# Stationary weights in the input projections, and every other FFN output unit in plain fp32, in a decoder trunk on eight cores

## The chip, the cores and the metric

One Trainium2 chip, all 8 cores, each running the same program on its own share of the tokens; the cores don't talk to each other. The time is that of the slowest core, in device microseconds. "Unit" below is one weight block of 128 x 2048 fp32, 1 MB.

## What is computed

A trunk of two layers on 512 prompt tokens and 8 decode tokens, in fp32: mixer, ConvFFN, mixer, ConvFFN, with a LayerNorm after each. Cut to what the change touches:

```
def conv_ffn(x, s_ffn, w_in, w_dw, b_dw, w_out):          # both layers
    u = x @ w_in                                          # 1024 -> 5632
    c, s_ffn = causal_dwconv(u, s_ffn, w_dw, b_dw)        # width 3 over time
    a, g = jnp.split(c, 2, axis=-1)
    return (jax.nn.silu(g) * a) @ w_out, s_ffn            # 2816 -> 1024
def short_conv_mixer(x, s_conv, w_in, w_dw, b_dw, w_out): # layer 1
    gate_b, gate_c, h = jnp.split(x @ w_in, 3, axis=-1)   # 1024 -> 3072
    conv, s_conv = causal_dwconv(gate_c * h, s_conv, w_dw, b_dw)
    return (gate_b * conv) @ w_out, s_conv
x = layer_norm(ALPHA * x + h, ln_g, ln_b)                 # after each of the four
```

Layer 0's mixer is gated linear attention beside retention; the change leaves it alone.

## The kernel before

Each core has a window of 72 tokens (64 of its own, 6 that the convolutions look back on, 2 decode tokens) and reads all the weights, 100 units in one fixed order: 14 of the first mixer's input, 4 of its output, then 33 of the first FFN, 16 of the short convolution, 33 of the second FFN. An "in" unit is 1024 x 256 of an input matrix (8 blocks k of 128 rows), an "out" unit 256 x 1024 of an output matrix. An FFN iteration i projects two in units (a group g, four tiles of 128 features) and, from i = 3 on (LAG), multiplies out unit i - 3; there are 11 groups. The short convolution has 4 groups of three in units and 4 out units (SC_LAG = 2).

Precision: a matmul in fp32r is one pass with short operands, so every unit is split into w_hi (ACT, L898, a copy that rounds) and w_lo (DVE, L1099, the rest), and each product is three matmuls, hi*hi, lo*hi and hi*lo, by `products` (L592, L593, L594). Token matrices are split in the same way (x_hi, x_lo; h_hi, h_lo).

SP issues all weight loads (L495) into 9 raw slots, w_raw and late_raw. A slot is free when PE has used the unit that was in it. The split ones lie in 7 slots for hi and 9 for lo. ACT and DVE each work through a list written out by hand; `split_to` puts the splits of the units some 7 ahead at fixed places in it.

In an FFN the order is: PE, `rows_of`: tokens stationary (72 columns), 256 weight columns moving, result 72 x 512 in PSUM. ACT, `copy_rows` (L1034): to SBUF, with rows that are no token set to zero. PE, `turn` (L841): four transposes of 72 columns, so that features lie on partitions. ACT, `newest` (L1055, L1056): the bias and the newest tap, and the last rows for the state. DVE, `conv` (L1393, L1397): the other two taps. ACT, `gate` (L1060): silu. DVE, `hidden` and `parts_of_h` (L1406, L1412, L1414): product h and its two parts. PE, `project`: h stationary, 512 columns moving, 12 matmuls. A norm (`norm`, `norm_turn`, L815 and L1349 to L1372) lies between the stages; POOL does half a gain (L569), loads the norm's rows and stores the states.

Of the kernel before, what the change touches and what calls it, by code (L numbers as in the profile page):

```python
# [27 lines left out]
P = 128  # L28
# [56 lines left out]
def slots_of(few, many, again):  # L85

    first = U_FFN[0]
    old = [(first + i) % few for i in range(few)]
    late = old[:again] + list(range(few, many)) + old[again:]
    return [n % few for n in range(first)] + [late[(n - first) % many] for n in range(first, N_UNITS)]  # L90

def unit_before(slots, n):

    return next((m for m in range(n - 1, -1, -1) if slots[m] == slots[n]), None)

def turn_of(slots, n):

    return slots[:n + 1].count(slots[n])  # L100

RAW_SLOT, HI_SLOT = slots_of(RING, RING_LATE, 2), slots_of(HI, HI_LATE, HI)

def columns(sizes):
    at, out = 0, {}
    for name, n in sizes:
# [10 lines left out]
                      ("ret_kdec", NV * RH), ("is_row", NV), ("rot_tok", NC * 2 * 64), ("ret_pdec", NC * RH), ("is_prefix", 1), ("is_token", 1)])  # L119

def tables(core):
# [53 lines left out]
    put("is_token", (np.arange(NT) >= (0 if core else HALO))[:, None])  # L176
# [67 lines left out]
def build(nc, x_slots, x_rows, w_low, w_units, gate_up, vecs_in, tabs_in, masks_in, gla_in, ret_in, ln_rows, ret_rows, gla_row,  # L244
# [26 lines left out]
    with ctx:  # L271
# [71 lines left out]
        x_hi, x_lo = sb("x_hi", [P, KD, NT], F32R), sb("x_lo", [P, KD, NT], F32R)  # L343
        h = sb("h", [P, 2, 2, NT])
# [3 lines left out]
        act_g, c_gate = sb("act_g", [P, 2, 2, NT]), sb("c_gate", [P, 2, 2, NT])  # L348
# [3 lines left out]
        u_tok = sb("u_tok", [NT, 4, 512])  # L352
        ln_stats, ln_mean = sb("ln_stats", [NT, 2, 6]), sb("ln_mean", [NT, 2])
        rstd = sb("rstd", [NT, 2])
# [42 lines left out]
        ACCUM, ROWS, TURNED, NORMED = (2, 0), (1, 3), (4, 5), (6, 7)  # L397
        rows_done, rows_copied, turned = sem("rows_done"), sem("rows_copied"), sem("turned")
        h_ready, out_done, x_ready = sem("h_ready"), sem("out_done"), sem("x_ready")
        H_FIRST = {"mix": 0, 0: N_MIXOUT, "sc": N_MIXOUT + NQ, 1: N_MIXOUT + NQ + N_GROUPS}  # L400
        GROUP = {0: 0, "sc": NQ, 1: NQ + N_GROUPS}
        ROW = {0: 0, "sc": NQ, 1: NQ + 2 * N_GROUPS}
        group_of = [g for g in range(NQ)] + [NQ + j // 2 for j in range(2 * N_GROUPS)] + [NQ + N_GROUPS + g for g in range(NQ)]
# [6 lines left out]
        def bank_free(e, g):  # L410

            g -= len(TURNED)
            if g < 0:
                e.wait_ge(sem("f_r_made"), NV)
            elif NQ <= g < NQ + N_GROUPS:
                e.wait_ge(h_ready, H_FIRST["sc"] + g - NQ + 1)
            else:
                l, i = (0, g) if g < NQ else (1, g - NQ - N_GROUPS)
                e.wait_ge(sem("conv_made"), NQ * l + i + 1)
                e.wait_ge(sem("last_made%d" % l), i + 1)  # L420
# [12 lines left out]
        def ffn_used(l, norm):  # L433
            own = []
            for i in range(NQ + LAG):
                if i < NQ:
                    own += [None, (rows_done, ROW[l] + i + 1)]
                if i >= LAG:
                    own.append(None if i + 1 < NQ + LAG else (out_done, 2 * norm + 2))
            return own  # L440

        sc_used = []
        for j in range(N_GROUPS):
            sc_used += [None, (rows_done, ROW["sc"] + 2 * j + 1), (rows_done, ROW["sc"] + 2 * j + 2)] + [None] * (j >= SC_LAG)
# [17 lines left out]
        def wait_split(e, n):  # L462

            e.wait_ge(lo_made, n + 1)
# [47 lines left out]
        def _(e):  # L512
# [47 lines left out]

            e.wait_ge(piece_done, len(pieces))
            load_rows(0)

# [10 lines left out]
            gain_half(1)  # L575
            e.wait_ge(sem("last_made0"), NQ)
            e.dma_start(last0, last[0][:, :, :]).then_inc(sem("stored"), 16)
            load_rows(2)
            gain_half(2)
            e.wait_ge(sem("lastc_made"), N_GROUPS)  # L580
            e.dma_start(last_c, lastc[:, :, :]).then_inc(sem("stored"), 16)
            load_rows(3)
            e.wait_ge(sem("last_made1"), NQ)
# [5 lines left out]
        def _(e):  # L589
# [201 lines left out]

            def mix_out(i):
# [26 lines left out]
            def rows_of(un, r, units, norm, first):  # L819

                if r >= 2:
                    e.wait_ge(rows_copied, r - 1)
                elif r:
                    e.wait_ge(sem("f_r_made"), NV)
                for s in range(units):
                    wait_split(e, un + s)
                    wh, wl = parts(un + s, KD)
# [4 lines left out]
                    mm.then_inc(rows_done if s == units - 1 else unit_used, 1)  # L832

            def turn(g, sources):

                bank_free(e, g)
                n = 0
                for r, tiles in sources:
                    e.wait_ge(rows_copied, r + 1)
                    for t in range(tiles):  # L840
                        mm = e.transpose(ps[:, TURNED[g % 2], n * NT:(n + 1) * NT], u_tok[:, r % 4, t * P:(t + 1) * P], ident[0:NT, 0:NT])  # L841
                        n += 1
                mm.then_inc(turned, 1)

            def ffn(l, norm):
                un = U_FFN[l]
                for i in range(NQ + LAG):
                    if i < NQ:
                        rows_of(un, ROW[l] + i, 2, norm, i == 0)
                        un += 2  # L850
                    if 0 < i <= NQ:
                        turn(GROUP[l] + i - 1, [(ROW[l] + i - 1, 4)])
                    if i >= LAG:
                        e.wait_ge(h_ready, H_FIRST[l] + i - LAG + 1)
                        project(un, h_hi, h_lo, 2 * (i - LAG), NF, norm + 1)
# [6 lines left out]
            for j in range(N_GROUPS + SC_LAG):  # L862
                if j < N_GROUPS:
                    r = ROW["sc"] + 2 * j
                    rows_of(un, r, 2, 1, j == 0)
                    if j:
                        turn(GROUP["sc"] + j - 1, [(r - 2, 4), (r - 1, 2)])
                    rows_of(un + 2, r + 1, 1, 1, False)
                    un += 3
                if j == N_GROUPS - 1:  # L870
                    turn(GROUP["sc"] + j, [(r, 4), (r + 1, 2)])
                if j >= SC_LAG:
                    e.wait_ge(h_ready, H_FIRST["sc"] + j - SC_LAG + 1)
# [6 lines left out]
        def _(e):  # L880
# [10 lines left out]
            def split_to(limit):  # L891

                while at_split[0] < min(limit, N_UNITS):
                    n = at_split[0]
                    at_split[0] += 1
                    e.wait_ge(loaded[RAW_SLOT[n]], 16 * turn_of(RAW_SLOT, n))
# [118 lines left out]
            def norm(n, last_unit):  # L1015
                split_to(last_unit + AHEAD - 3)
                e.wait_ge(sem("ln_var"), n + 1)
                e.activation(rstd[:, 0:1], ln_mean[:, 1:2], ACT.Sqrt, bias=eps[0:NT, :]).then_inc(sem("ln_root"), 1)
# [577 lines left out]
```

## Time and profile before

| | before |
|---|---|
| median of 2 runs | 474.62 us (474.5 to 474.73) |
| profiled execution | 473.86 us |
| its span on the slowest core | 471.8 us |
| spans of the eight cores | 467.6 to 471.8 us |
| mean granted clock, both dies | 0.949 |
| PE busy | 414.7 us, 88% |
| weight loads of PE (PEld) | 363.6 us, 77% |
| DVE busy | 373.2 us, 79% |
| ACT busy | 279.2 us, 59% |
| moved by DMA | 114.69 MB, 243 GB/s |

Busy is the union of an engine's instruction records; PE's overlap (a 128 x 256 matmul has a record of 0.28 us and the next starts 0.12 us later), so the pace has to be read from starts. A weight load of PE is recorded apart, as PEld, and runs under the matmul before it. The clock is the share of TensorE's 2.4 GHz that was granted, 1.00 or 0.50 at any one moment. "A <- B" in waits means that A sat idle until B ended.

### The profile page before, as it was taken

The numbers are of one execution on the slowest core, as the hardware profiler recorded it, in microseconds if no ns is written. First come the engines' busy times: TensorE is split into PE (matmuls) and PEld (weight loads), VectorE is DVE, ScalarE is ACT, GpSimd is POOL, SyncE is SP. The second block draws the span as 40 slices with busy tenths as digits, with TensorE's granted clock in tenths as the row PEclk, the third lists the DMA queues.
The fourth block names the chain that finished last, engine by engine and source line by source line (L and its number), as shares of the span: only waits on it lengthen the run. The fifth ranks groups of instructions, "written<-read, shape, count | busy, mean of one in ns | idle before, by whom it ended". The sixth has DMA issues, their size and how long they took to land. (4 is left out here: it accounts for less than half of the span.)

```text
span 471.8 us, 7563 instructions; the slowest of 8 cores (467.6 to 471.8 us)
## 1 busy us (share of the span) xinstructions
PE 414.7 (88%) x2994; PEld 363.6 (77%) x2994; DVE 373.2 (79%) x661; ACT 279.2 (59%) x346; POOL 36.9 (8%) x44
## 2 busy tenths in 40 slices
PE   1798869899999997999999978699966999999963
PEld 0598769899799975998888864699836999888731
DVE  2558788724095148999999998879999999999985
ACT  3574701113273235698988876467554997897921
POOL 4007000000026001100000000200002000000001
PEclk9889969999799999899999998799997999999988
DMA  7999302211753289999999999999996999999400
GB/s 195 349 318 337 121 0 90 90 36 57 203 192 111 90 225 338 346 293 335 341 341 336 330 344 334 289 313 310 340 340 207 306 322 333 340 344 338 156 10 23
DMA packets 17573, 114.69 MB, mean 243 GB/s; under 512 B 2173, under 2 KB 2437, under 8 KB 4738
## 3 DMA queue, kind: packets, MB, share of 16 engines
q1 hardware_dynamic: 16162, 109.94, 70.8%
q0 software_dynamic: 1376, 4.26, 2.9%
q8 instruction: 24, 0.39, 0.3%
q14 instruction: 11, 0.09, 0.1%
HBM read 112.35 MB, written 1.84 MB: 242 GB/s over the span
## 5 line engine op out<-in xcount | busy, mean ns | idle before, releaser
L1099 DVE TENSOR_TENSOR w_lo<-w_raw,w_hi 128x2048 fp32r<-128x2048 f32 x58 | 131.7, 2302 | 31.6 <-ACT w_hi L898 31.5
L898 ACT ACTIVATE w_hi<-w_raw 128x2048 fp32r<-128x2048 f32 x58 | 108.7, 1913 | 3.8 <-DMA w_raw<-w_units 3.8
L592 PE MATMUL ps<-w_hi,x_hi 128*72 128x256 f32 x320 | 91.2, 285 | 1.3 <-DVE w_lo L1099 0.8
L593 PE MATMUL ps<-w_hi,x_lo 128*72 128x256 f32 x320 | 90.7, 283 | 0.0
L594 PE MATMUL ps<-w_lo,x_hi 128*72 128x256 f32 x312 | 88.6, 284 | 0.0
L592 PE MATMUL ps<-w_hi,xp_hi 128*128 128x256 f32 (+1 forms) x280 | 85.5, 306 | 2.5 <-DVE w_lo L1110 2.3
L593 PE MATMUL ps<-w_hi,xp_lo 128*128 128x256 f32 (+1 forms) x280 | 82.8, 296 | 0.0
L594 PE MATMUL ps<-w_lo,xp_hi 128*128 128x256 f32 (+1 forms) x280 | 82.8, 296 | 0.0
L592 PEld LDWEIGHTS ps<-w_hi,xp_hi 128*128 128x128 f32 (+1 forms) x280 | 54.5, 195 | 5.7 <-DVE w_lo L1110 2.9
L593 PEld LDWEIGHTS ps<-w_hi,xp_lo 128*128 128x128 f32 (+1 forms) x280 | 54.5, 195 | 0.1
L594 PEld LDWEIGHTS ps<-w_lo,xp_hi 128*128 128x128 f32 (+1 forms) x280 | 54.5, 195 | 0.0
L592 PEld LDWEIGHTS ps<-w_hi,x_hi 128*72 128x72 f32 x320 | 46.1, 144 | 2.8 <-DVE w_lo L1099 1.0
L593 PEld LDWEIGHTS ps<-w_hi,x_lo 128*72 128x72 f32 x320 | 46.3, 145 | 1.0
L1099 DVE TENSOR_TENSOR late_lo<-late_raw,w_hi 128x2048 fp32r<-128x2048 f32 x19 | 42.7, 2284 | 3.3 <-ACT w_hi L898 3.3
L594 PEld LDWEIGHTS ps<-w_lo,x_hi 128*72 128x72 f32 x312 | 45.2, 145 | 0.0
L592 PE MATMUL ps<-w_hi,h_hi 128*72 128x512 f32 x80 | 33.3, 416 | 9.2 <-DVE h_lo L1414 7.7
L594 PE MATMUL ps<-late_lo,x_hi 128*72 128x256 f32 x136 | 38.7, 285 | 0.0
L1034 ACT ACTIVATE u_tok<-ps,tabs 72x512 f32<-72x512 f32 (+1 forms) x30 | 19.6, 653 | 30.4 <-PE ps L594 30.4
L898 ACT ACTIVATE w_hi<-late_raw 128x2048 fp32r<-128x2048 f32 x19 | 35.9, 1914 | 2.3 <-DMA late_raw<-w_units 2.3
L592 PE MATMUL ps<-late_hi,x_hi 128*72 128x256 f32 x128 | 36.8, 288 | 0.2 <-DVE x_lo L1372 0.2
L593 PE MATMUL ps<-late_hi,x_lo 128*72 128x256 f32 x128 | 36.6, 286 | 0.0
L593 PE MATMUL ps<-w_hi,h_lo 128*72 128x512 f32 x80 | 32.8, 409 | 0.0
(239 smaller groups left out, 686.1 us busy)
## 6 DMA issues: line engine op xcount, KB each, us to landing
w_raw<-w_units SPq DMA_DIRECT2D x73, 1024.0 KB, 11.8
late_raw<-w_units SPq DMA_DIRECT2D x27, 1024.0 KB, 12.6
rows<-ln_rows POOLq DMA_DIRECT2D x8, 288.0 KB, 11.3
xp_raw<-x_slots SPq DMA_DIRECT2D x4, 512.0 KB, 7.8
tabs<-tabs_in SPq DMA_DIRECT2D x1, 817.0 KB, 19.1
ret_new<-f_r POOLq DMA_DIRECT2D x1, 768.0 KB, 9.6
ss_r<-ret_in SPq DMA_DIRECT2D x1, 512.0 KB, 25.9
vecs<-vecs_in SPq DMA_DIRECT2D x1, 384.0 KB, 25.3
```

What stands on the lines that cost most here:

```text
L592: e.matmul(out, hi, wh, start=start, stop=False)
L593: e.matmul(out, lo, wh, start=False, stop=False)
L594: return e.matmul(out, hi, wl, start=False, stop=stop)
L898: e.activation(lead_of(n), raw(n), ACT.Copy).then_inc(hi_made, 1)
L1034: e.activation(u_tok[:, r % 4, 0:tiles * P], ps[0:NT, ROWS[r % 2], 0:tiles * P], ACT.Copy, scale=tab("is_token", NT)).then_inc(rows_copied, 1)
L1099: e.tensor_tensor(low(n), raw(n), lead_of(n).bitcast(F32), ALU.subtract).then_inc(lo_made, 1)
```

## The change

Three things change in the later stages, from the first FFN on.

First, the input projections. Weights are stationary, 128 columns at a time, and the tokens move: x_hi and x_lo lie side by side in x_parts, so that w_hi meets both in one matmul of 144 columns, and w_lo meets x_hi in one of 72. Features come out on partitions, so `copy_rows`, `turn` and `newest` are gone. PSUM holds two sums per tile, which ACT (`copy_lo`) and DVE (`add_parts`) add into the tile "whole". The newest tap and its bias move from ACT to DVE (`conv`), the last rows to POOL (`newest_of`), the cast to h_hi from DVE to ACT (`lead_of_h`).

Second, PLAIN: out units 0, 2, 4, ... of each FFN (6 of 11, 12 in all) are not split. PE multiplies the raw weights with h in plain fp32 (`project_plain`).

Third, since no copy zeroes the rows that are no token, the norm does it: its scale and its bias row are multiplied by a mask (POOL, `mask_bias`; one small scaling on DVE).

```
-            def rows_of(un, r, units, norm, first):
...
-                        if first and s == 0 and k % 4 == 0:
-                            e.wait_ge(x_ready, 2 * norm + k // 4 + 1)
-                        mm = products(ps[0:NT, ROWS[r % 2], s * UC:(s + 1) * UC], x_hi[:, k, :], x_lo[:, k, :], wh[:, k, :], wl[:, k, :], k == 0, k == KD - 1)
+            def columns_of(un, bank, norm, last_one):
+
+                wait_split(e, un)
+                wh, wl = parts(un, KD)
+                if norm is not None:
+                    e.wait_ge(x_ready, 2 * norm + 2)
+                for f in range(2):
+                    o, c = 2 * f * NT, slice(f * P, (f + 1) * P)
                     for k in range(KD):
+                        e.matmul(ps[:, bank, o:o + 2 * NT], wh[:, k, c], x_parts[:, k, :, :].rearrange("p h w -> p (h w)"), start=k == 0, stop=False, skip_group_check=True)
+                        mm = e.matmul(ps[:, bank, o:o + NT], wl[:, k, c], x_parts[:, k, 0, :], start=False, stop=k == KD - 1, skip_group_check=True)
+                mm.then_inc(u_done if last_one else unit_used, 1)
...
+PLAIN = {n for l in range(DEPTH) for i, n in enumerate(ffn_out_units(l)) if i % 2 == 0}
...
+            def project_plain(un, kk, norm):
+
+                e.wait_ge(loaded[RAW_SLOT[un]], 16 * turn_of(RAW_SLOT, un))
+                w = raw(un).rearrange("p (k c) -> p k c", k=2)
+                for i in range(2):
+                    for f in range(2):
+                        mm = e.matmul(ps[0:NT, ACCUM[i], :], h[:, kk + f, :], w[:, f, i * HALF:(i + 1) * HALF], start=kk + f == 0, stop=kk + f == NF - 1)
...
             def bank_free(e, g):
...
+                if 1 <= g < 3:
                     e.wait_ge(sem("f_r_made"), NV)
...
+                first, share = (0, 3) if g < NQ else (NQ, 2) if g < NQ + N_GROUPS else (NQ + N_GROUPS, 3)
+                if g - first >= share:
+                    e.wait_ge(u_whole, g - share + 1)
...
+            def copy_lo(g, units):
+
+                e.wait_ge(u_done, g + 1)
...
+                e.activation(from_lo[:, g % 2, 0:2 * units, :].rearrange("p (b t) w -> p b t w", t=2), src[:, :, :, 1, :], ACT.Copy).then_inc(sem("lo_copied"), 1)
...
+            def add_parts(g, units):
+
+                e.wait_ge(sem("lo_copied"), g + 1)
+                if g >= 2:
+                    wait_kept(g - 2)
...
+                e.tensor_tensor(dst, src[:, :, :, 0, :], lo, ALU.add).then_inc(u_whole, 1)
+                e.wait_ge(u_whole, g + 1)
...
             def conv(l, i):
                 g = GROUP[l] + i
+                add_parts(g, 2)
...
+                for f in range(4):
+                    ins = e.tensor_scalar(t[:, f, :], b[:, f, :], vec(wl, 2 * NU + 4 * i + f), vec(wl, 3 * NU + 4 * i + f), ALU.mult, ALU.add)
+                link(ins)
```

On PE, at the place where a group of the first FFN ends and an out unit begins, there stood before (late_ are the added slots, u_tok the copied rows, h_hi and h_lo the parts of h):

```order
L593 MATMUL ps<-late_hi,x_lo 72x256
L594 MATMUL ps<-late_lo,x_hi 72x256
L841 MATMUL ps<-tabs,u_tok 128x72 x4
L592 MATMUL ps<-w_hi,h_hi 72x512
L593 MATMUL ps<-w_hi,h_lo 72x512
L594 MATMUL ps<-w_lo,h_hi 72x512
```

and now, at the first out unit, which is a plain one:

```order
L882 MATMUL ps<-x_parts,w_hi 128x144
L883 MATMUL ps<-x_parts,w_lo 128x72
L882 MATMUL ps<-x_parts,w_hi 128x144
L883 MATMUL ps<-x_parts,w_lo 128x72
L840 MATMUL ps<-w_raw,h 72x512 x4
L882 MATMUL ps<-x_parts,w_hi 128x144
L883 MATMUL ps<-x_parts,w_lo 128x72
```

The result's shape has turned from 72 x 256 to 128 x 144 and 128 x 72, the turns are gone, and the out unit has four matmuls instead of twelve. A whole in unit is now 16 of L882 and 16 of L883, where it was 8 of each of L592 to L594.

On DVE, one iteration of the first FFN before:

```order
L1406 TENSOR_TENSOR h<-u,act_g 128x144
L1412 CAST h_hi<-h 128x144
L1414 TENSOR_TENSOR h_lo<-h,h_hi 128x144
L1393 SCALAR_TENSOR_TENSOR u<-ps,vecs,u 128x69 x4
L1394 TENSOR_TENSOR u<-u,past 128x4x2
L1397 SCALAR_TENSOR_TENSOR u<-ps,vecs,u 128x68 x4
L1099 TENSOR_TENSOR late_lo<-late_raw,late_hi 128x2048 x2
```

and now, one with an out unit that is split:

```order
L1464 TENSOR_TENSOR h<-u,act_g 128x144
L1434 TENSOR_TENSOR whole<-ps,from_lo 128x288
L1450 TENSOR_SCALAR u<-whole,vecs 128x72 x4
L1453 SCALAR_TENSOR_TENSOR u<-whole,vecs,u 128x69 x4
L1454 TENSOR_TENSOR u<-u,past 128x4x2
L1457 SCALAR_TENSOR_TENSOR u<-whole,vecs,u 128x68 x4
L1470 TENSOR_TENSOR h_lo<-h,h_hi 128x144
```

The add L1434 and the four scalings L1450 have come in ahead of the taps, the cast has gone, and h_lo stands behind the convolution of the next group instead of ahead of it; in iterations with a plain out unit it is absent.

## Rows read from the trace of the kernel before

**Rows 1.** Page, busy tenths in 40 slices of 11.8 us.
```profile
PE   1798869899999997999999978699966999999963
...
DVE  2558788724095148999999998879999999999985
...
DMA  7999302211753289999999999999996999999400
```

**Rows 2.** Windows: us, PE, PEld, DVE, ACT, POOL busy (count), clock, DMA share, GB/s.
```profile
187.80:293.00 105.20, 98.94 (x700) 85.46 (x701) 102.84 (x178) 85.25 (x112) 1.65 (x3) 0.97 1.00 333
300.60:351.70 51.10, 48.03 (x357) 43.39 (x358) 46.66 (x65) 34.34 (x29) 0.40 (x1) 0.96 0.99 317
359.30:462.70 103.40, 98.16 (x700) 85.38 (x701) 98.39 (x166) 80.77 (x110) 0.97 (x2) 0.97 0.76 252
...
384.10:418.80 34.70, 34.70 (x260) 30.38 (x258) 34.42 (x62) 29.78 (x41) 0.00 (x0) 1.00 1.00 341
```

**Rows 3.** Timeline of PE, first FFN: start, us, engine line op out<-in.
```profile
212.76 0.28 PE L592 MATMUL ps<-w_hi,x_hi 128*72 128x256 f32 x1
...
213.47 0.41 PE L841 MATMUL ps<-tabs,u_tok 72*128 72x72 f32 x4
...
213.96 0.39 PE L593 MATMUL ps<-w_hi,h_lo 128*72 128x512 f32 x1
...
215.82 0.40 PE L592 MATMUL ps<-w_hi,h_hi 128*72 128x512 f32 x1
```

**Rows 4.** Timeline of DVE, one iteration of the first FFN.
```profile
244.52 0.30 DVE L1406 TENSOR_TENSOR h<-u,act_g 128x144 f32<-128x144 f32 x1
...
247.05 2.28 DVE L1099 TENSOR_TENSOR late_lo<-late_raw,late_hi 128x2048 fp32r<-128x2048 f32 x1
...
253.65 0.30 DVE L1406 TENSOR_TENSOR h<-u,act_g 128x144 f32<-128x144 f32 x1
```

**Rows 5.** Timeline of PE just after the first norm.
```profile
189.64 0.41 PE L594 MATMUL ps<-w_lo,x_hi 128*72 128x256 f32 x1
...
191.77 0.41 PE L592 MATMUL ps<-w_hi,x_hi 128*72 128x256 f32 x1
```

**Rows 6.** Waits of the second FFN: us in total, times, longest.
```profile
PE ps L592 <- DVE h_lo L1414: 4.1, 1, 4.1
```

**Rows 7.** Timeline, loads (PEld) and matmuls (PE) of two short pieces.
```profile
25.63 0.52 PEld L634 LDWEIGHTS ps<-a_lr,up 33*128 33x128 f32 x4
...
26.14 1.94 PE L637 MATMUL ps<-up,a_lr 33*128 33x256 f32 x8
...
95.76 0.59 PEld L689 LDWEIGHTS ps<-q_r,k_r 128*72 128x72 f32 x8 [0.17 <-issue]
```

**Rows 8.** Records by line: duration ns min/median/max, first and last start.
```profile
L634 PEld LDWEIGHTS ps<-a_lr,up x4: 182/187/188, 25.6 to 26.0; 33*128 33x128 f32 x4
...
L689 PEld LDWEIGHTS ps<-q_r,k_r x8: 139/145/145, 95.8 to 96.2; 128*72 128x72 f32 x8
...
L711 PEld LDWEIGHTS ps<-v_tok,kg_tok x24: 132/134/136, 95.4 to 116.7; 128*64 128x64 f32 x24
...
L764 PEld LDWEIGHTS ps<-v_last,kr_end x24: 188/192/192, 181.3 to 184.0; 72*128 72x128 f32 x24
...
L637 PE MATMUL ps<-up,a_lr x8: 376/376/425, 26.1 to 27.7; 33*128 33x256 f32 x8
```

**Rows 9.** Timeline at the first norm, PE and DVE.
```profile
187.87 0.31 PE L592 MATMUL ps<-w_hi,x_hi 128*72 128x256 f32 x1 [0.24 <-DVE x_lo L1372]
...
186.18 0.14 DVE L1363 TENSOR_SCALAR rstd<-rstd 72x1 f32<-72x1 f32 x1
...
188.11 0.46 DVE L1372 TENSOR_TENSOR x_lo<-ps,x_hi 128x288 fp32r<-128x288 f32 x1 [0.39 <-ACT x_hi L1026]
```

**Rows 10.** Chain in the short-convolution stage: start, us, what.
```profile
322.79 0.46 DVE u L1429 x2
```

**Rows 11.** Timeline of POOL at the second norm; idle before it in brackets.
```profile
296.99 1.25 POOL L569 TENSOR_TENSOR xn<-xn,rows 72x512 f32<-72x512 f32 x1 [103.92 <-ACT xn L1020]
```

More of the change, by code:

```diff
@@ L82, with ffn_out_units, slots_of @@
 N_UNITS = U_FFN[1] + 3 * NQ
-def slots_of(few, many, again):
-    first = U_FFN[0]
+def ffn_out_units(l):
+    at, out = U_FFN[l], []
+    for i in range(NQ + LAG):
+        if i < NQ:
+            at += 2
+        if i >= LAG:
+            out.append(at)
+            at += 1
+    return out
+PLAIN = {n for l in range(DEPTH) for i, n in enumerate(ffn_out_units(l)) if i % 2 == 0}
+def slots_of(few, many, again, units):
+    first = sum(n < U_FFN[0] for n in units)
     old = [(first + i) % few for i in range(few)]
     late = old[:again] + list(range(few, many)) + old[again:]
-    return [n % few for n in range(first)] + [late[(n - first) % many] for n in range(first, N_UNITS)]
+    return {n: m % few if m < first else late[(m - first) % many] for m, n in enumerate(units)}
 def unit_before(slots, n):
-    return next((m for m in range(n - 1, -1, -1) if slots[m] == slots[n]), None)
+    return next((m for m in range(n - 1, -1, -1) if m in slots and slots[m] == slots[n]), None)
 def turn_of(slots, n):
-    return slots[:n + 1].count(slots[n])
-RAW_SLOT, HI_SLOT = slots_of(RING, RING_LATE, 2), slots_of(HI, HI_LATE, HI)
+    return sum(slots[m] == slots[n] for m in slots if m <= n)
+RAW_SLOT = slots_of(RING, RING_LATE, 2, list(range(N_UNITS)))
+HI_SLOT = slots_of(HI, HI_LATE, HI, [n for n in range(N_UNITS) if n not in PLAIN])
 def columns(sizes):
@@ L462, in wait_split @@
         def wait_split(e, n):
-            e.wait_ge(lo_made, n + 1)
+            if n in PLAIN:
+                e.wait_ge(loaded[RAW_SLOT[n]], 16 * turn_of(RAW_SLOT, n))
+            else:
+                e.wait_ge(lo_made, sum(m <= n for m in HI_SLOT))
         def parts(n, k):
@@ L559, in load_rows, with mask_bias, newest_of @@
                 e.dma_start(rows[:, 1, :], ln_rows[n, 1].partition_broadcast(NT)).then_inc(sem("rows_loaded"), 16)
+            def mask_bias(n):
+                e.wait_ge(sem("rows_loaded"), 32 * (n + 1))
+                e.tensor_scalar(rows[:, 1, :], rows[:, 1, :], tab("live_signs", NT)[:, 0:1], None, ALU.mult).then_inc(sem("rows_live"), 1)
+            def newest_of(l):
+                for i in range(NQ):
+                    g = GROUP[l] + i
+                    e.wait_ge(u_whole, g + 1)
+                    e.tensor_copy(last[l][:, 4 * i:4 * i + 4, :], whole[:, g % 2, 0:4, W - 2:NT]).then_inc(sem("last_made%d" % l), 1)
             e.wait_ge(piece_done, len(pieces))
             load_rows(0)
+            mask_bias(0)
             def gain_half(n):
```

201 lines of the change are left out of this document (96 added, 105 removed).

## The prediction

> **What bounds the kernel now.** I read the page's slices first [rows 1]. From slice 16 (about 177 us) to slice 37 PE, DVE and the DMA engines mostly stand at 8 or 9: none of them is idle for long, so the time goes to whichever has most to do per unit of weights. I then cut the span by the three stages that the change rewrites [rows 2]: the first FFN from the first projection at 187.8 to 293.0 (105.2 us), the short-convolution stage 51.1 us, the second FFN 103.4 us. In the first FFN DVE is busy 102.84 of 105.20 us, PE 98.94, DMA share 1.00 at 333 GB/s. In the quiet middle of the second FFN PE is busy all 34.70 us, which are four iterations of 8.68 us.
>
> One FFN iteration is three units of 1 MB (two "in", one "out"). For each engine, from pace (start to start), not from busy time, since matmuls overlap:
> - PE [rows 3]: a projection matmul of 256 moving columns starts every 0.1185 us (212.76 to the turns at 213.47 are six intervals). 24 of them are 2.84 us a unit. A matmul of 512 columns takes 0.233 us (213.96 to 215.82 are eight intervals, 1.86 us), twelve are 2.80 us. The four turns L841 and one such matmul lie between 213.47 and 213.96, so the turns take 0.49 - 0.23 = 0.26 us, 0.064 each. Sum 2 x 2.84 + 2.80 + 0.26 = 8.74 us, the 8.68 above.
> - DVE [rows 4]: h at 244.52, the next h at 253.65: 9.13 us. h, its two parts and the convolution last until 247.05 (2.53 us), three remainders "w_lo" fill the other 6.6 us, 2.2 each.
> - DMA: 3.15 MB at the 341 GB/s of the quiet stretch [rows 2] is 9.2 us; a lead of loaded units lets the second FFN run at 8.68 us for a while.
>
> So the three are within 6% of each other. An edit that relieves one of them gives almost nothing; an edit that adds 10% to PE makes PE the bound. Over a whole FFN, PE's own work is 22 x 2.84 + 11 x 2.80 + 11 x 0.26 = 96.2 us, in the short-convolution stage 12 x 2.84 + 4 x 2.80 + 24 x 0.064 = 46.8 us. The stages take 105.2, 103.4 and 51.1: PE loses 9.0, 7.2 and 4.3 us. About 1.7 us of each is the low clock after a norm (from 189.64 to 191.77 ten intervals of 0.213 us; about 3.4 us run at half speed [rows 5]); the largest other piece is the wait for the last h_lo at a stage's end, 4.1 us in the second FFN [rows 6].
>
> **What the change does to PE's "in" units.** Before, the 72 tokens are stationary and 256 weight columns move: three matmuls for each of 8 k. Now 128 weight columns are stationary: for each k and each half a load of w_hi with 144 moving columns (x_hi and x_lo side by side), then a load of w_lo with 72. That is 32 load and matmul pairs a unit instead of 24, and 1792 instead of 1344 over 56 units. The columns streamed fall from 6144 to 3456 a unit. At the 0.46 ns a column of [rows 3] the pairs would take 0.067 and 0.033 us: less than half the present time. That is the visible gain. What decides is what the load of a 128-column stationary operand costs once so little is streamed behind it.
>
> The profile has no fp32r matmul with fewer than 256 moving columns, so I bound the pace from neighbours:
>
> So each load and matmul costs about 0.114 us (between 0.111 and 0.117), whether it streams 144 or 72. A unit is 32 x 0.114 = 3.65 us instead of 2.84. Over 56 units: 1792 x 0.114 - 1344 x 0.1185 = 204.3 - 159.3 = **+45.0 us**. Bounds: 0.106 gives 14.3 us less, 0.1185 (the pace of the present matmuls) 8.1 us more.
>
> The Trainium skill ("TensorE: Matmul & The Clock Gate", section "LDWEIGHTS (loading the stationary operand)") says that a load takes its column count divided by 1.2 GHz whatever the rows, 106.7 ns for 128. By an estimate from that page the new projections are 1792 x 0.1067 = 191 us and the whole about 496 us; the slope of [rows 8] agrees with it at its low end.
>
> **The other terms on PE.**
> - The turns L841 (72-column transposes, 112 of them at 0.064 us) go: **-7.2 us**.
> - Twelve out units, every other one from the first, are multiplied in plain fp32 straight from the loaded weights: 4 matmuls in place of 12. L637, plain fp32 with 256 moving columns, takes (1.94 - 0.376) / 7 = 0.223 us a record, two records a matmul [rows 7, 8]; with 512 columns 0.446 a record, 8 records, 3.57 us. Four times the fp32r pass would be 3.72, and I keep that as the upper end. Against 2.80: 12 x 0.77 = **+9.2 us**.
> - The first projection after a norm now waits for both halves of x (its banks 6 and 7 are also those the halves lie in). Before, it started at 187.87 after the first x_lo; the second ends at 188.57 [rows 9]: 3 x 0.7 = **+2.1 us**. One dependent scaling of 0.15 us (L1363 has 0.14) now comes before the first x_tok, four times: **+0.6 us**.
> - What PE loses to waits shrinks, because PE is now last and everything else is ahead of it. At a stage's end it has two or more out units (6 us) to do while the last group passes through copy, add, convolution, gate and product (4 to 5 us). I keep the 1.7 us of low clock a stage and drop the rest: 9.0 + 7.2 + 4.3 - 3 x 1.7 = 15.4, **-15.4 us**.
>
> Sum: 45.0 - 7.2 + 9.2 + 2.1 + 0.6 - 15.4 = +34.3 us. The profiled execution took 473.86 us with a span of 471.8, so 2.1 us lie outside; it is 0.76 us below the median of 474.62. 473.86 + 34.3 = 508.2, at the median 508.9: **509 us**.
>
> **Edits costed at nothing, and their cover.** DVE: an iteration now has an add from PSUM (0.46 us, the price of x_lo, 128x288 from PSUM [rows 9]), four scalings (0.92 us; two are 0.46 [rows 10]), a cast of 0.25 less, and where the out unit is plain no h_lo (0.2) and two remainders instead of three. That is 2.5 + 0.5 + 0.9 - 0.2 + 6.6 = 10.3 us, or 7.8 with a plain unit; mean (6 x 7.8 + 5 x 10.3) / 11 = 8.9, before 9.13. PE's new iteration is 2 x 3.65 + 3.57 or 2.80 = 10.1 to 10.9 us, and covers it. If PE had no such load, DVE's 8.9 and DMA's 9.2 would set the iteration again. ACT loses four "u" activations, a 72x512 copy and half a split, and gains one copy and a cast. POOL takes the bias mask (twice the 72x512 of L569's 1.25 us) and 22 copies of 128x16: it waited 103.9 us before L569 at the end of the first FFN [rows 11], so the mask is done long before its norm. DVE's add waits for POOL's copy of two groups earlier, some 20 us old. No byte is added to the DMAs; at 10.4 us an iteration they need 300 GB/s of the 341.
>
> **The rivals.**
> - Loads don't bind (chance 0.09). A transpose with a 128-column stationary operand has a pace of 0.064 us (L841 [rows 3]). If fp32r loads went like that, a unit would take 32 x 0.064 = 2.0 us and DVE and DMA would bound: 11 x 9.2 + 1 = 102 us an FFN, 16 x 3.07 = 49 us the middle, so 105.2 + 103.4 + 51.1 - 102 - 102 - 49 = 6.7 us less, **467 us**; with PE's tail waits gone at best 460. It decides if the pair falls under (9.2 - 3.2) / 64 = 0.094 us. Against it: L634 and the record lengths [rows 7, 8]. The Trainium skill (same page, section "Back-to-back issue gap") gives about 81 ns a matmul for a stream of load and matmul pairs of N = 128; by that estimate a unit is 2.6 us and this rival holds. L634's 0.111 speaks against it for 4-byte operands.
> - Narrow fp32r is streamed as slowly as plain fp32 (chance 0.07): four column times, 144 columns 0.27 us and 72 columns 0.13: 0.40 a pair of matmuls instead of 0.228, 896 times: +154 us, **663 us**. No row excludes it, but 256 and 512 columns scale without a step.
> - The clock (chance 0.04): PE now streams half as much of the time. If it stayed at 1.2 GHz through one FFN, where the pace doubles [rows 5], that stage alone would take some 100 us more, **over 600 us**. For it: the same weights would give the array less to stream. Against: PE is never without an instruction here, and the stages as they are have a mean clock of 0.96 to 0.97 [rows 2].
> - The forecast (chance 0.80): loads bind at 0.106 to 0.1185, 495 to 519 us; plain fp32 at 3.72 (+1.8), twice the low clock after each norm (+5) and a third of the waits kept (+5) lead to about 530.
>
> **Numbers.** The predicted time is 509, the range 495 to 530; outside lie the three rivals with 0.20 together. A measurement of this kernel can tell about 2% (9.5 us) from no change. Slower by over 2%: 0.91 (forecast, slow fp32r, clock). Within 2%: 0.05, faster 0.04, both from the first rival.
>
> **What would show it.** In the profile after: loads of 128 columns 0.11 us apart with a record near 190 ns, 144 and 72 columns at the same pace; PE's weight loads near 90% busy in the stages; FFNs of about 118 us, the middle 57; DVE with idle time that ends on PE or ACT's copy; DMA below 300 GB/s in the FFNs. A pair under 0.09 us, or DVE still 98% busy, would prove me wrong on the fast side; 144-column matmuls at twice the pace of 72-column ones on the slow side; a granted clock near 0.5 in mid-stage would be the clock rival.

## Result and profile after

| | before | after |
|---|---|---|
| median | 474.62 us (473.63 to 475.43, 8 runs) | 584.92 us (584.05 to 595.85, 9 runs) |
| profiled span, slowest core | 471.8 us | 582.1 us |
| spans of the eight cores | 467.6 to 471.8 us | 577.0 to 582.1 us |
| mean granted clock | 0.949 | 0.810 to 0.818 |

The ratio is 1.2326 with an interval of 1.2311 to 1.2341. In some executions of any kernel the cores of one die show a lower granted clock and a longer time (595.85 here, 665.84 in one run below); ratios leave these out. The direction is as forecast, the size is not: 110 us more, where the sum had 34, and the range ended at 530. All rows of after are core 0's, the slowest.

The page, busy and granted clock in tenths in 40 slices of 14.6 us [rows 1]:

```profile
span 582.1 us, 8077 instructions; the slowest of 8 cores (577.0 to 582.1 us)
...
PE   2978789999997999999999699999859999999994
...
DVE  2596794319238976678975663465589565789744
...
PEclk9999699979999555599999855556965556999998
DMA  8996022246259854489999934445953544999700
```

PE is now the bound, as forecast: 9 almost everywhere from the first FFN on, while DVE and DMA fall back. But the row PEclk has three runs of 5 and 6, one at the start of each rewritten stage. They are the surprise.

The windows of the three stages and the norms between them, then four stretches inside the stages. Columns are those of [rows 2]: length, then busy time and count of PE, PEld, DVE, ACT and POOL, clock, DMA share, GB/s.

```profile
187.70:326.60 138.90, 138.90 (x809) 119.95 (x810) 102.24 (x210) 60.22 (x56) 10.04 (x16) 0.79 0.80 259
326.60:335.50 8.90, 2.98 (x13) 1.39 (x11) 7.61 (x13) 2.39 (x5) 2.35 (x3) 0.73 0.92 298
335.50:425.10 89.60, 86.74 (x432) 80.59 (x432) 48.71 (x64) 30.19 (x24) 6.56 (x2) 0.61 0.57 181
425.10:433.70 8.60, 2.00 (x10) 1.08 (x9) 7.54 (x14) 3.74 (x6) 2.35 (x3) 0.70 0.44 144
433.70:572.50 138.80, 138.79 (x809) 119.98 (x810) 97.85 (x197) 54.75 (x53) 8.75 (x13) 0.79 0.59 187
...
187.70:242.30 54.60, 54.60 (x257) 54.60 (x257) 40.05 (x70) 21.02 (x18) 7.82 (x7) 0.50 0.59 204
262.00:322.00 60.00, 60.00 (x411) 47.78 (x411) 46.70 (x106) 26.64 (x29) 1.82 (x7) 1.00 0.98 311
...
335.50:402.10 66.60, 66.60 (x301) 64.42 (x302) 33.90 (x37) 22.21 (x17) 5.94 (x1) 0.50 0.46 150
433.70:492.30 58.60, 58.59 (x262) 55.91 (x263) 40.98 (x73) 23.17 (x20) 6.73 (x5) 0.51 0.46 146
```

The stages took 105.2, 51.1 and 103.4 us before and take 138.9, 89.6 and 138.8 now: +33.7, +38.5 and +35.4. With 2.7 us for norms and end, that is the whole difference of the spans (110.3). Inside the stages PE is granted 0.50, the level of 1.2 GHz, for 54.6, 66.6 and 58.6 us, and PE is busy for practically all of that time. Before, about 3.4 us of a stage ran so [rows 5].

The timeline of PE where the first of these stretches begins and ends, and at full clock (start, us, engine line op out<-in; in brackets idle time before, and what ended it):

```profile
187.67 0.46 PE L882 MATMUL ps<-x_parts,w_hi 128*128 128x144 f32 x1 [1.08 <-DVE x_parts L1410]
...
195.34 0.47 PE L882 MATMUL ps<-x_parts,w_hi 128*128 128x144 f32 x1
...
241.85 0.47 PE L882 MATMUL ps<-x_parts,w_hi 128*128 128x144 f32 x1
242.11 0.35 PE L883 MATMUL ps<-x_parts,w_lo 128*128 128x72 f32 x1
242.27 2.81 PE L840 MATMUL ps<-w_raw,h 128*72 128x512 f32 x3
...
270.05 0.31 PE L882 MATMUL ps<-x_parts,late_hi 128*128 128x144 f32 x1
270.20 0.24 PE L883 MATMUL ps<-x_parts,w_lo 128*128 128x72 f32 x1
...
270.72 0.31 PE L882 MATMUL ps<-x_parts,late_hi 128*128 128x144 f32 x1
...
284.62 3.63 PE L840 MATMUL ps<-late_raw,h 128*72 128x512 f32 x8
```

The weight loads of the full-clock piece (timeline of PEld):

```profile
270.02 0.19 PEld L882 LDWEIGHTS ps<-x_parts,late_hi 128*128 128x128 f32 x1
...
270.91 0.19 PEld L882 LDWEIGHTS ps<-x_parts,late_hi 128*128 128x128 f32 x1
```

From 187.67 to 195.34 are 18 pairs of L882 and L883, 0.426 us a pair, 0.213 for each load with its matmul. From 270.05 to 270.72 are three pairs: 0.223 us, 0.1115 each. Within a pair the matmuls' starts are uneven (0.15 us behind L882, 0.07 behind L883), while the loads start evenly, eight intervals in 0.89 us. So the same instructions run at half speed from the stage's start until its first out unit, L840 at 242.27, and at full speed once that unit is done. The second FFN does the same (its first out unit is at 488.31). In the short-convolution stage, whose out units are split, the change comes with the first out unit too:

```profile
396.91 0.68 PE L634 MATMUL ps<-w_hi,h_hi 128*72 128x512 f32 x1
...
401.66 0.63 PE L636 MATMUL ps<-w_lo,h_hi 128*72 128x512 f32 x1
402.09 0.32 PE L882 MATMUL ps<-x_parts,w_hi 128*128 128x144 f32 x1
...
402.60 0.31 PE L882 MATMUL ps<-x_parts,w_hi 128*128 128x144 f32 x1
```

At half speed for 54.6 + 66.6 + 58.6 = 179.8 us, PE loses 89.9 us. Before it lost about 3 x 1.7 = 5.1, so the low clock adds 84.8 us, 77% of the loss. The mean clocks of the three stages (0.79, 0.61 and 0.79, before 0.97, 0.96 and 0.97 [rows 2]) give 85 us as well.

### The profile page after: what moved, and what is told of

Its sections match the earlier page's. It is cut to its first block, busy times and chain, and to the rows that moved or that the text cites. A ratio compares the mean times of both kernels' runs of the same rounds, so it can differ in the third digit from the quotient of the medians.

```text
span 582.1 us, 8077 instructions; the slowest of 8 cores (577.0 to 582.1 us)
## 1 busy us (share of the span) xinstructions
PE 531.9 (91%) x3282; PEld 466.6 (80%) x3282; DVE 376.8 (65%) x725; ACT 226.5 (39%) x230; POOL 62.3 (11%) x70
## 4 chain that ended last, share of the span: by engine, by line
PE 80%; DVE 12%; ACT 3%; DMA 2%; issue 1%; SPq 0%; DVEq 0%; ACTq 0%
PE ps L882 31%; PE ps L883 17%; PE ps L840 8%; PE ps L634 7%; PE ps L635 6%; PE ps L636 6%; DVE w_lo L1137 3%; DMA xp_raw<-x_slots 2%; ACT w_hi L942 2%; DVE rstd L1398 1%; PE ps L771 1%; DVE ln_stats L1388 1%; DVE xn L1387 1%; PE ps L756 1%; PE ps L869 1%
## 5 line engine op out<-in xcount | busy, mean ns | idle before, releaser
L882 PE MATMUL ps<-x_parts,w_hi 128*128 128x144 f32 x672 | 211.6, 381 | 2.2 <-DVE x_parts L1410 2.2
L883 PE MATMUL ps<-x_parts,w_lo 128*128 128x72 f32 x624 | 175.5, 292 | 0.0
L882 PEld LDWEIGHTS ps<-x_parts,w_hi 128*128 128x128 f32 x672 | 169.7, 253 | 4.8 <-issue 4.4
L883 PEld LDWEIGHTS ps<-x_parts,w_lo 128*128 128x128 f32 x624 | 158.3, 254 | 1.4 <-issue 1.2
L1137 DVE TENSOR_TENSOR w_lo<-w_raw,w_hi 128x2048 fp32r<-128x2048 f32 x50 | 116.1, 2344 | 53.1 <-ACT w_hi L942 52.9
L883 PE MATMUL ps<-x_parts,late_lo 128*128 128x72 f32 x272 | 77.7, 295 | 0.0
L882 PE MATMUL ps<-x_parts,late_hi 128*128 128x144 f32 x224 | 74.0, 392 | 1.1 <-DVE x_parts L1410 1.1
L883 PEld LDWEIGHTS ps<-x_parts,late_lo 128*128 128x128 f32 x272 | 70.3, 258 | 0.8 <-issue 0.7
L882 PEld LDWEIGHTS ps<-x_parts,late_hi 128*128 128x128 f32 x224 | 58.8, 262 | 1.9 <-issue 1.8
L1079 ACT ACTIVATE from_lo<-ps 128x288 f32<-128x288 f32 (+1 forms) x26 | 11.2, 430 | 126.0 <-PE ps L883 126.0
L1434 DVE TENSOR_TENSOR whole<-ps,from_lo 128x288 f32<-128x288 f32 (+1 forms) x26 | 12.4, 476 | 47.2 <-ACT from_lo L1079 47.2
L1137 DVE TENSOR_TENSOR w_lo<-w_raw,late_hi 128x2048 fp32r<-128x2048 f32 x14 | 32.6, 2345 | 3.7 <-ACT late_hi L942 3.7
L942 ACT ACTIVATE late_hi<-w_raw 128x2048 fp32r<-128x2048 f32 x14 | 26.4, 1904 | 10.8 <-DMA w_raw<-w_units 10.8
```

The source lines that it names most:

```text
L882: e.matmul(ps[:, bank, o:o + 2 * NT], wh[:, k, c], x_parts[:, k, :, :].rearrange("p h w -> p (h w)"), start=k == 0, stop=False, skip_group ...
L883: mm = e.matmul(ps[:, bank, o:o + NT], wl[:, k, c], x_parts[:, k, 0, :], start=False, stop=k == KD - 1, skip_group_check=True)
L942: e.activation(lead_of(n), raw(n), ACT.Copy).then_inc(hi_made, 1)
L1079: e.activation(from_lo[:, g % 2, 0:2 * units, :].rearrange("p (b t) w -> p b t w", t=2), src[:, :, :, 1, :], ACT.Copy).then_inc(sem("lo_co ...
L1137: e.tensor_tensor(low(n), raw(n), lead_of(n).bitcast(F32), ALU.subtract).then_inc(lo_made, 1)
L1434: e.tensor_tensor(dst, src[:, :, :, 0, :], lo, ALU.add).then_inc(u_whole, 1)
```

## Experiments

Two theories stood after the result. **A:** PE streams too little behind each load to bring the clock up once a norm has brought it down; out units bring it up. **B:** the plain fp32 units, or how they alternate with the projections, cause it. Beside them, what each part of the change is worth alone was to be measured.

### Wider w_lo matmuls

```
-mm = e.matmul(ps[:, bank, o:o + NT], wl[:, k, c], x_parts[:, k, 0, :], ...)
+mm = e.matmul(ps[:, bank, o:o + 2 * NT], wl[:, k, c], x_parts[:, k, :, :].rearrange("p h w -> p (h w)"), ...)
```

> The changed kernel with one difference: the w_lo matmul also moves 144 columns (x_hi and x_lo; the extra product w_lo*x_lo is added to the sum, so the result is a little more exact). Same loads, same number of matmuls, 4608 columns a unit streamed where it was 3456. Theory CLOCK (the loads set the pace, and a stream that keeps the array filled less than half of the time does not lift the clock from 1.2 GHz; the kernel spends about 190 us at it in the changed stages): if this streaming is enough to lift it, the time falls from 585 to about 495 us, with 32 loads still 0.111 us apart; if it isn't enough, 585 and the clock as before. Theory LOADS ONLY (the time is the loads, the clock follows something else): 585 us. Theory STREAM (columns decide): slower, about 600 us.

Measured: 583.49 us (583.16 to 583.82), ratio 1.2343 (1.2295 to 1.239). The kernel also adds the small product of w_lo and x_lo. The full-clock timeline of PE, core 7:

```profile
269.94 0.27 PE L882 MATMUL ps<-x_parts,late_hi 128*128 128x144 f32 x1
...
270.95 0.28 PE L883 MATMUL ps<-x_parts,w_lo 128*128 128x144 f32 x1
```

and its window of the first low stretch (columns as above):

```profile
187.70:242.30 54.60, 54.57 (x256) 54.60 (x257) 39.53 (x70) 21.08 (x18) 9.11 (x7) 0.50 0.56 200
```

Nine intervals in 1.01 us are 0.112 each. A third more columns (4608 a unit for 3456) costs nothing, so the load sets the pace at full clock, as forecast; but it doesn't lift the clock either.

### All out units split

```
-PLAIN = {... if i % 2 == 0}
+PLAIN = {... if i < 0}
```

> The changed kernel with no plain fp32 units: all 22 FFN out units are split again. Theory CLOCK: any out unit (512 moving columns behind a 72-column load) lifts the clock, split or plain, so the low stretches stay, a little shorter (the first out unit takes 5.6 us at low clock, not 7); each of 12 units is 0.6 us shorter on PE and DVE's 12 more remainders are covered: about 575 us. Rival: only the plain units lift the clock; then the FFNs stay at 1.2 GHz throughout and the time passes 700 us. Rival: DVE's work was what the plain units relieved; then slower than 585 us.

Measured: 576.8 us (576.65 to 665.84, 3 runs), ratio 1.22 (1.2155 to 1.2244). The page's clock, slices of 14.4 us:

```profile
PEclk9899699989999555599999955556965555999998
```

The three runs of 5 stand where they stood. Theory B falls. The plain units only cost their own time: 8 us by the medians, 6 by the ratios, each against the kernel before in the same comparison (474.62 us there, 473.02 here); the sum had 9.2.

### Matmuls that keep PE streaming through the norm

The useless matmuls write banks that are free and whose contents are overwritten.

```
 def norm_turn(n):
+    for _ in range(6):
+        e.matmul(ps[:, 6, :], ident, tabs[:, 0:512], start=True, stop=True)
     (turns of x_tok)
+    e.matmul(ps[:, 1, :], ident, tabs[:, 0:512], start=True, stop=True)
```

> The changed kernel with useless matmuls while PE waits for a norm: six plain fp32 ones of 512 columns before the turns of x, one more after them, in banks that are free (their results are overwritten). They keep the array streaming until the stage begins. Theory CLOCK, part two (the load-bound stream can't lift the clock but can hold it, as it does between out units): the stages begin at 2.4 GHz and stay there, 585 falls to about 500 us. If it can't hold it: the clock falls some us into each stage, 575 to 590 us.

Measured: 560.17 us (558.01 to 560.61); the cores' spans run from 529.0 to 556.2 us, at mean clocks of 0.866 to 0.917, so no ratio is given. Neither branch of the expectation came in, 500 us or 575 to 590: the clock held in some stages and not in others. In the first FFN it held on no core. Core 0's window of it:

```profile
191.00:242.00 51.00, 50.25 (x241) 49.74 (x241) 37.52 (x61) 19.36 (x19) 8.38 (x7) 0.52 0.52 172
```

Between 196 and 236 us all eight cores stand at 0.50. One and the same stretch of the second FFN, windows on core 0 and on core 3:

```profile
412.00:440.00 28.00, 27.82 (x244) 27.02 (x243) 27.65 (x40) 17.65 (x15) 7.17 (x5) 1.00 0.75 250
```

```profile
412.00:440.00 28.00, 28.00 (x142) 28.00 (x141) 24.43 (x38) 15.26 (x13) 5.90 (x3) 0.53 0.48 161
```

Six of the eight cores ran this stretch at 1.00, and core 5, late, at 0.94. The same stream of loads can thus run at full clock for 28 us, and PE gets through 244 matmuls in place of 142. But the clock can be lost in mid-stream. On core 0 in the short-convolution stage it went after PE had stood for a moment (timeline of PE):

```profile
355.43 0.31 PE L885 MATMUL ps<-x_parts,w_hi 128*128 128x144 f32 x1
...
356.98 0.45 PE L885 MATMUL ps<-x_parts,late_hi 128*128 128x144 f32 x1 [1.15 <-DVE whole L1437]
```

Its windows before and behind that point:

```profile
320.00:355.00 35.00, 34.73 (x232) 26.98 (x230) 26.16 (x21) 16.88 (x14) 8.21 (x4) 1.00 0.81 266
355.00:379.00 24.00, 22.85 (x108) 22.16 (x108) 14.33 (x28) 7.80 (x8) 0.00 (x0) 0.54 0.50 166
```

Core 3 began the second FFN at full clock too (first projection at 410.86, pairs 0.223 us apart) and went to 0.426 us a pair at 413.90, with no wait of more than 0.2 us in the five us ahead of it; why it fell alone stays open.

### Both together

The edits of the first and the third kernel.

> e1 and e3 together: 144 moving columns behind both loads (with the product w_lo*x_lo), and the useless matmuls during each norm. In e3 the clock, once up, held through the start of the second FFN on seven of eight cores, and fell in the first FFN and in the short convolution some us after PE had waited 0.7 to 1.2 us. Theory SHARE: a third more streaming holds the clock through such waits more often: 495 to 525 us, low stretches fewer than in e3 on every core. Rival: only the waits matter, not the streaming: like e3, 556 us on the slowest core, low stretches at the same places.

Measured: 513.83 us (513.74 to 513.93), ratio 1.0847 (1.0816 to 1.0877). Each edit alone left 583 and 560. The list of cores (span, mean clock) and core 2's window of the first FFN:

```profile
core 0: 511.8 us, clock 0.944
...
core 2: 498.8 us, clock 0.977
```

```profile
187.70:290.00 102.30, 101.59 (x773) 88.43 (x772) 95.11 (x191) 52.91 (x51) 8.87 (x16) 1.00 0.94 311
```

With 144 columns behind every load the stream kept the high clock far more often than with 144 and 72 in turn. The first FFN shows it best, since PE stands there once for a split in both kernels. Timelines of PE, core 4 of the warm kernel with 144 and 72 and core 4 of this one:

```profile
193.49 0.49 PE L885 MATMUL ps<-x_parts,w_hi 128*128 128x144 f32 x1 [0.75 <-DVE w_lo L1140]
```

```profile
195.53 0.33 PE L885 MATMUL ps<-x_parts,w_hi 128*128 128x144 f32 x1 [0.72 <-DVE w_lo L1140]
```

With nearly the same wait, all eight cores of this kernel run 187.70 to 290.00 at 1.00, where all eight of the other stand at 0.50 from 196 to 236: waits alone don't decide. In the short-convolution stage the clock still fell on seven of the eight (0.79 to 0.82 from 300 to 356 us, 1.00 on core 2). Core 2 shows the changed kernel with hardly any low clock: 498.8 us. The forecast's span was 471.8 + 34.3 = 506.1.

### 256 columns behind each load

Both matmuls move 256 columns: x_hi and x_lo, and the next 112 columns of x_parts, whose sums nobody reads. As in the first kernel, the product of w_lo and x_lo is thus added.

```
-e.matmul(ps[:, bank, o:o + 2 * NT], wh[:, k, c], x_parts[:, k, :, :].rearrange("p h w -> p (h w)"), ...)
+e.matmul(ps[:, bank, o:o + 256], wh[:, k, c], x_parts[:, k:k + 2, :, :].rearrange("p k h w -> p (k h w)")[:, 0:256], ...)
 (w_lo's the same; copy_lo and add_parts read at the new offsets;
  x_parts has a ninth block, filled once, for the neighbours of the eighth)
```

> The changed kernel with 256 moving columns in both matmuls of a projection step: x_hi, x_lo and the next 112 columns of x_parts, whose sums land in columns of the bank that nobody reads. 32 loads of 128 columns a unit as before, but 8192 columns streamed where it was 3456. After e1 (4608 columns a unit, 583 us, clock as low as before) the theory SHARE says: what holds the clock down is how little of the time the array is streamed behind these loads. Then this kernel, which does 2.4 times the streaming for nothing, is at 2.4 GHz but for a few us a stage, with a pace of 0.119 us, 3.8 us a unit: about 505 us. Rival WIDTH: the 128-column loads hold it down, whatever streams behind them: clock as in the changed kernel, pace 0.213 at low clock, 585 to 595 us.

Measured: 520.33 us (519.72 to 520.94), ratio 1.0984 (1.095 to 1.1018). Timeline of PE, core 5:

```profile
230.12 0.28 PE L882 MATMUL ps<-x_parts,w_hi 128*128 128x256 f32 x1
...
231.31 0.28 PE L882 MATMUL ps<-x_parts,w_hi 128*128 128x256 f32 x1
```

Two of its windows, just after the norm and further on, and the timeline between them:

```profile
190.00:193.00 3.00, 3.00 (x16) 3.00 (x16) 3.00 (x6) 3.00 (x2) 1.68 (x3) 0.50 1.00 412
...
200.00:240.00 40.00, 40.00 (x308) 36.73 (x308) 39.64 (x87) 20.34 (x20) 6.43 (x6) 1.00 0.88 296
```

```profile
194.44 0.38 PE L883 MATMUL ps<-x_parts,w_lo 128*128 128x256 f32 x1
194.65 0.28 PE L882 MATMUL ps<-x_parts,w_hi 128*128 128x256 f32 x1
```

PE streams 8192 columns a unit in place of 3456, each matmul costs 0.119 us instead of 0.1115 at full clock, and the kernel is 65 us faster. The norm has no useless matmuls here: the clock was at 0.50 behind it too and came up at about 194.5, 6 us after the first projection (188.54) and without an out unit. The loads and their order are the same; what is streamed behind them differs. That bears theory A out.

### Plain fp32 out units alone

From the kernel before, with the projections untouched.

```
+PLAIN = {n for l in range(DEPTH) for i, n in enumerate(ffn_out_units(l)) if i % 2 == 0}
...
+if un in PLAIN: project_plain(un, 2 * (i - LAG), norm + 1)     # raw weights, h_all
+else: project(un, h_hi, h_lo, 2 * (i - LAG), NF, norm + 1)
 (ACT and DVE skip the splits of these units)
```

> The kernel before with the plain units alone: every other FFN out unit in plain fp32 (12 in all), projections as before with tokens stationary. PE gets 12 x 0.6 to 0.8 us more (7 to 9 us), DVE 12 x 2.2 us less (26 us) but was only level with PE and DMA. Theory: 474 to 482 us, that is same or a little slower; the whole loss of the change comes from the projections. Rival: DVE was the bound and the units pay: 465 to 470 us.

Measured: 467.21 us (466.73 to 467.68), ratio 0.9883 (0.984 to 0.9926). A longer comparison of the same kernel:

> The kernel before with every other FFN out unit in plain fp32, once more beside e5: 467 us as in e4 by both theories; what counts is its distance to e5.

Measured: 467.01 us (465.41 to 467.55), ratio 0.9853 (0.9827 to 0.9878). This part of the change gains 1.2 to 1.5%, although PE does more work. The first FFN, windows of core 5:

```profile
187.70:290.00 102.30, 101.59 (x684) 82.02 (x683) 91.46 (x169) 75.95 (x108) 1.64 (x3) 0.98 0.99 339
```

DVE has come down from 102.84 of 105.20 us [rows 2] to 91.46 of 102.30, PE is busy nearly throughout and DMA moves 339 GB/s. The wait for the last h_lo in the second FFN, 4.1 us [rows 6], is no longer in the list of waits. How much of the gain is that wait and how much is DVE's relief isn't taken apart by this run. So the loss of the change lies in the projections, but for the 6 to 8 us that the plain units cost beside them; the mask in the norm was not run alone.

### Only the last out units plain, and two further mixtures

```
-... if i % 2 == 0}
+... if i >= NQ - 3}                      # three in each FFN, six in all
```

> The kernel before with only the last three out units of each FFN in plain fp32 (6 in all). In the kernel before DVE splits four units in a row (8.9 us) while PE waits 4.1 us for the last h_lo of the stage; in e4 these waits are gone. Theory TAIL (the gain of e4 is the end of each FFN): 466 to 469 us, as good as e4 or better, since PE gets only 6 x 0.6 us more. Rival SPREAD (DVE's relief in every iteration is the gain): 471 to 474 us.

Measured: 466.39 us (465.99 to 466.91), ratio 0.9844 (0.982 to 0.9867). It beats both kernels and can't be told from the one with twelve plain units (467.01 in the same comparison). Of its expectation the branch TAIL (466 to 469) came in and SPREAD (471 to 474) did not: three plain units at each FFN's end bring the whole gain. Its first FFN (core 6):

```profile
187.70:290.00 102.30, 99.70 (x695) 83.57 (x693) 96.69 (x175) 81.00 (x110) 1.65 (x3) 0.98 1.00 341
```

DMA share 1.00 at the 341 GB/s that [rows 2] shows at most: by that row, what is left to gain in this stage isn't on PE or DVE. Two more, with plain units 1 and 4 added, and with five useless matmuls ahead of each norm's turns:

> e5 with two more plain out units in each FFN, units 1 and 4, five in all: DVE has 4 x 2.2 us less to do in the iterations where it is level with DMA, PE 4 x 0.6 us more. If DVE still holds e5 in mid-stage: 462 to 465 us. If DMA (3.15 MB an iteration) does: 466 to 468 us, no gain.

Measured: 466.9 us (465.62 to 468.26), ratio 0.9836 (0.9798 to 0.9874). No gain over the six.

> e5 (the kernel before with the last three out units of each FFN plain) with five useless plain fp32 matmuls of 512 columns while PE waits for a norm. In the kernel before about 3.4 us at the start of each of the three stages run at low clock, and PE is then the engine waited for. Theory: these are saved in part, 3 x 1 to 1.7 us, 461 to 464 us. Rival: the stages are bound by DVE and DMA, so that a faster start only waits later: 466 us as e5. Rival: the useless matmuls outlast the wait: 467 to 470 us.

Measured: 466.3 us (465.4 to 476.64), too wide for a ratio. The cores' mean clock rose from 0.953 to 0.967 up to 0.965 to 0.986, and the time stayed. In the first FFN that fits the DMA share (0.99); in the second, where it is 0.76, the reason stays open.

### Narrow moving side in the old order

The kernel before, with each projection matmul cut into two of 128 moving columns, so 48 loads of 72 columns a unit instead of 24. Two sums lie open in one bank at a time, and part of them is missing from the result, so only its times are read.

```
+for q in range(2):
+    c = slice(q * P, (q + 1) * P)
+    e.matmul(o, x_hi[:, k, :], wh[:, k, c], ...)   # o: 128 columns of the bank
+    e.matmul(o, x_lo[:, k, :], wh[:, k, c], ...)
+    mm = e.matmul(o, x_hi[:, k, :], wl[:, k, c], ...)
```

> The kernel before (tokens stationary, 72-column loads) with every projection matmul cut into two of 128 moving columns: 48 loads of 72 columns a unit, the same columns streamed. This takes the width of the load apart from the narrowness of the moving side. Theory LOAD WIDTH (a load costs its columns, about 0.06 us for 72; fp32r matmuls narrower than 256 columns cost nothing extra): a pace of 0.060 to 0.070 us, 2.9 to 3.4 us a unit instead of 2.84, the clock as in the kernel before: 478 to 500 us. Rival PER LOAD (each load and matmul costs about 0.11 us whatever the width): 48 x 0.111 = 5.3 us a unit, 56 x 2.5 = 140 us more, about 610 us. Rival NARROW (fp32r under 256 columns is streamed slower): the same direction, over 560 us.

Measured: 479.34 us (479.3 to 480.11), ratio 1.0101 (1.007 to 1.0133). Timeline of PE, core 5:

```profile
239.78 0.23 PE L835 MATMUL ps<-w_hi,x_lo 128*72 128x128 f32 x1
...
240.95 0.23 PE L835 MATMUL ps<-w_hi,x_lo 128*72 128x128 f32 x1
```

Eighteen intervals in 1.17 us: 0.065 us each. An fp32r matmul with 128 moving columns costs 0.51 ns a column, near the 0.46 of 256 columns, and with a load of 72 columns it goes 1.7 times as fast as with one of 128. So it is the width of the load that makes 0.1115, not the narrow moving side. The clock stays at 0.949 to 0.967: 72-column loads with 128 columns behind them hold it.

## Why the prediction was wrong, and where it was right

**Missed: the wait term of the sum.** "I keep the 1.7 us of low clock a stage and drop the rest" carried a cost from a stream of 256 columns behind every load over to one of 144 and 72. The low clock measured 89.9 us in the three stages, against 5.1 in the sum. The dropping of the rest was sound in the FFNs, where PE is busy 138.90 of 138.90 us; in the short-convolution stage one wait was left (from its list of waits):

```profile
PE ps L634 <- DVE h_lo L1470: 2.9, 1, 2.9
```

**Missed with it: the clock rival.** It had the right cause ("PE now streams half as much of the time") but a chance of 0.04, since "PE is never without an instruction here" and the stages before had a clock of 0.96. The rows show why neither bears: PE is busy 54.60 of 54.60 us at a clock of 0.50. A record of PE is no measure of what is streamed: the one of L883 at 270.20 is 0.24 us long, where 72 columns at the 0.46 ns of [rows 3] are 0.033. And the mean of before was that of another stream. The sign that it had named, a granted clock near 0.5 within a stage, is what the page shows. Its price missed too: "over 600" took one whole FFN; what happened was the first part of all three stages, until the first out unit, and 585.

The Trainium skill ("TensorE: Matmul & The Clock Gate", section "What's actually happening") has it that the throttled state is the default and that activity releases it. The trace agrees in that direction, but its busy column is not that activity: 100% busy went with 0.50 for 54.6 us.

**The other terms**, from rows at full clock:

| term | sum | measured | from |
|---|---|---|---|
| a load with its matmul | 0.114 | 0.1115 | 270.05 to 270.72 |
| in units | +45.0 | 1792 x 0.1115 - 159.3 = +40.5 | |
| turns | -7.2 | gone, -7.2 | |
| plain out unit | 3.57, +9.2 | some 3.4, +7.2; 6 to 8 by the kernel without them | 284.62 to 288.01 |
| both halves of x | +2.1 | 3 x (1.08 - 0.24) = +2.5 | 187.67, [rows 9] |
| scaling | +0.6 | not taken apart | |
| waits without the clock | -15.4 | gone but for 2.9, -12.5 | windows, wait for h_lo |
| low clock | 0 | +84.8 | windows |

The end of the plain unit is read back from the next pair: L883 starts at 288.16, 0.15 us behind its L882. The wait for both halves was read at the first norm and taken three times. With the measured sizes, and 0.6 kept, the sum is 40.5 - 7.2 + 7.2 + 2.5 + 0.6 - 12.5 + 84.8 = 115.9 us; the spans differ by 110.3, so 5.6 us are not accounted for. Without the clock it is 31.1, a span of 502.9, where the forecast had 34.3; core 2 of the kernel that nearly held the clock shows 498.8.

**Loads don't bind (0.09).** Wrong, as the forecast had it: 0.1115, above the 0.094 that would decide. The Trainium skill (same page, "LDWEIGHTS (loading the stationary operand)") makes it 106.7 ns for 128 columns; the trace comes within 5% of that. The same page's section "Back-to-back issue gap" gives about 81 ns a matmul for a stream of such pairs with N = 128. The rows here don't agree: at full clock the loads of 128 columns start 0.11 us apart (270.02 to 270.91).

**Narrow fp32r slow (0.07).** Wrong, though by the matmuls' starts alone one could think otherwise: 0.15 us behind the 144 columns of L882 and 0.07 behind the 72 of L883 look like the sign that the prediction had named for it. But with 144 columns in both the pace is still 0.112, and 128 columns behind a 72-column load have 0.065. Evenly spaced are the loads, and they set the pace.

**DVE and DMA relief worth nothing here.** Right for this kernel. Two rows from its list of waits (us in total, times, longest):

```profile
ACT from_lo L1079 <- PE ps L883: 126.0, 26, 17.7
...
DVE w_lo L1137 <- ACT w_hi L942: 52.9, 15, 10.1
```

ACT stands 126.0 us on PE's sums and DVE 52.9 us on ACT's splits; both only follow PE. In the kernel before it isn't quite so: "an edit that relieves one of them gives almost nothing" was too strong, since the plain units alone gave 1.2 to 1.5% there, where +9.2 on PE less the 4.1 of [rows 6] would have been a loss.

## What to carry to other kernels

Before making weights stationary and tokens moving, count what PE streams behind each load, and look in the trace at what pulls the clock up after each pause, because a stream of loads that looks 100% busy can stay at 1.2 GHz, as it did here, until wider work comes. Price such a change at both clock levels, and ask for each stage which instructions follow its first pause. A load of 128 four-byte columns cost 0.11 us here with 72 as with 144 columns behind it, so with 72 tokens it was cheaper to let the tokens stand (2.84 us a unit against 3.57); what did pay was plain fp32 straight from the raw weights for a few units at a stage's end.

## What was not expected of the hardware

- More streaming can be faster: 256 columns behind each load took 520.33 us, 144 and 72 took 584.92, with the same loads.
- The same instructions ran at 1.00 (244 matmuls in 28 us) on one core and at 0.53 (142) on another, though both had begun the stage at the high clock. After one pause of 1.15 us it fell and stayed down for some 24 us; once it fell without such a pause.
- What holds the clock isn't always what lifts it: with 144 columns in both matmuls nothing rose from 0.50 in 54.6 us, but with the norm filled in the same stream ran the first FFN at 1.00 on all eight cores. What exactly the chip looks at, the runs don't settle.
- Cores of one run can differ: spans of 529.0 to 556.2 us for one program, by which of them lost the clock.
